# Block attention over cached pages woven into two other stages of a decoder layer, memory attention with router tiles, and an expert loop with new buffers

**Profile.** The page is one execution under the profiler, slowest core; times in us unless marked ns, Lnnn a source line. Parts: engine busy times, 40 slices in busy tenths (PEclk is TensorE's granted clock), DMA queues, the critical chain, the costliest instruction groups (busy, mean ns, idle before and its releaser), DMA issues. The chain is left out here.

```text
span 3008.0 us, 36979 instructions; the slowest of 8 cores (2938.1 to 3008.0 us)
## 1 busy us (share of the span) xinstructions
PE 1543.5 (51%) x11188; PEld 899.3 (30%) x11188; DVE 978.4 (33%) x2282; ACT 737.0 (24%) x1469; POOL 519.2 (17%) x550
## 2 busy tenths in 40 slices
PE   4946555466544421112112995656654366666550
PEld 2512222253322221111111442322332144445440
DVE  2423343332555420000000432444334532233238
ACT  3544455502323210000000220132225021112113
POOL 0000000000000034434441000100000244444430
PEclk9966566557555555555555997866655588888875
DMA  9430000043000058887876104400242077777649
GB/s 178 162 52 1 1 1 1 5 106 49 1 1 1 1 84 129 131 132 114 131 138 100 23 1 147 87 19 1 70 141 77 10 141 149 142 158 144 144 122 322
DMA packets 138715, 256.96 MB, mean 85 GB/s; under 512 B 35310, under 2 KB 68718, under 8 KB 131360
## 3 DMA queue, kind: packets, MB, share of 16 engines
q0 software_dynamic: 83776, 164.27, 30.9%
q1 hardware_dynamic: 54752, 90.33, 9.7%
HBM read 459.02 MB, written 69.74 MB: 176 GB/s over the span
## 5 line engine op out<-in xcount | busy, mean ns | idle before, releaser
L1036 POOL DMA_INDIRECT kv<-cache_kv,idx x256 | 240.5, 940 | 672.4 <-SPq L123 392.3
L1048 PE MATMUL ps<-qT,kv 128*128 128x8 bf16 x1024 | 58.2, 168 | 278.3 <-DMA kv<-cache_kv,idx 186.2
L2140 DVE COPY yst<-ps 128x512 f32<-128x512 f32 (+1 forms) x192 | 125.6, 683 | 158.7 <-DMA y_scr<-yst,lst 111.9
L1118 DVE TENSOR_TENSOR RA<-RA,E 128x32 bf16<-128x32 bf16 x16 | 3.1, 192 | 490.3 <-ACT RA L1112 490.3
L491 PE MATMUL ps<-xnT,whg 128*128 128x512 bf16 (+1 forms) x480 | 121.1, 426 | 71.6 <-ACT h_qs L588 43.9
L871 PE MATMUL ps<-RA,pT 128*128 128x129 bf16 x576 | 86.7, 306 | 111.3 <-DVE pT L978 75.7
L1111 ACT ACTIVATE raw<-ps 128x512 bf16<-128x512 f32 x16 | 9.6, 597 | 511.9 <-remote 450.9
L1048 PEld LDWEIGHTS ps<-qT,kv 128*128 128x128 bf16 x1024 | 44.9, 105 | 291.0 <-issue 290.7
L1878 PE MATMUL ps<-RA,hT 128*128 128x512 bf16 (+1 forms) x176 | 62.7, 485 | 111.9 <-DVE yst L2140 106.4
L2149 DVE TENSOR_TENSOR hT<-ps,sgl 128x384 bf16<-128x384 f32 x64 | 31.4, 491 | 225.1 <-PE ps L1878 149.1
L1758 POOL DMA_INDIRECT y_scr<-yst,lst x96 | 94.4, 983 | 55.5 <-DVE yst L2140 31.8
(11 more groups left out here) (340 smaller groups left out, 3463.6 us busy)
## 6 DMA issues: line engine op xcount, KB each, us to landing
RA<-w_experts POOLq DMA_DIRECT2D x22, 1536.0 KB
wb<-w_experts POOLq DMA_DIRECT2D x10, 1536.0 KB
xt<-xall SPq DMA_DIRECT2D x17, 512.0 KB
xres<-xall SPq DMA_DIRECT2D x4, 2048.0 KB
mst<-cache_mem_k SPq DMA_DIRECT2D x32, 256.0 KB, 2.7
mst<-cache_mem_v SPq DMA_DIRECT2D x32, 256.0 KB
ya<-y_scr SPq DMA_DIRECT2D x8, 1024.0 KB, 11.9
yb<-y_scr SPq DMA_DIRECT2D x8, 1024.0 KB, 14.5
```

The lines of the kernel that those rows point to most:

```text
L1036: pool.indirect_dma_start(out=kv[:, n % KVR, :], out_offset=None, in_=ckv_d, in_offset=bass.IndirectOffsetOnAxis(idx[:, n:n + 1], 0)).then ...
L1048: i_ = pe.matmul(SC[i % 2][:, cc:cc + TS], lhsT=kv[:, n % KVR, h * 128:(h + 1) * 128], rhs=qT[:, h, 2048 + i * TS:2048 + (i + 1) * TS], st ...
L2140: dve.tensor_copy(out=yst[b % 3][0:rows, hf * 512:(hf + 1) * 512], in_=PS[6 + v % 2][0:rows, :]).then_inc(h_ys, 1)
```

**Starting point.**

| what | value |
|---|---|
| time, median of 3 runs | 2998.68 us (2985.56 to 3006.23) |
| profiled execution, its own time | 3009.09 us |
| its span on the slowest core | 3008.0 us |
| spans of the 8 cores | 2938.1 to 3008.0 us |
| TensorE busy, matmuls | 1543.5 us (51%) |
| VectorE / ScalarE / GpSimd busy | 978.4 / 737.0 / 519.2 us |
| data moved by the DMA queues | 256.96 MB in 138715 packets |
| HBM read / written | 459.02 / 69.74 MB |

**Task.**

```python
h = rmsnorm(x, norm_mix) @ w_in                      # 1024 -> 5632 columns
hq, hf, hi, hg, mq, mk, mv, ga, gb = jnp.split(h, IN_SPLITS, axis=-1)
oa, s_new = hgrn2_branch(hq, hf, hi, hg, lb, hg_norm, s0)   # 4 heads, state 128x128
k_all = k_new if k_past is None else jnp.concatenate([k_past, k_new], axis=1)
ob = moba_attention(heads(mq), k_all, v_all, q_pos, rel_table)
merged = sigmoid(ga) * (oa @ w_branch_a) + sigmoid(gb) * (ob @ w_branch_b)
x = x + merged @ w_mix_out
xq = (rmsnorm(x, norm_xattn) @ w_xq)
x = x + memory_attention(xq, mem_k, mem_v) @ w_xo    # 4 heads, 256 memory tokens
xf = rmsnorm(x, norm_ffn)
x = x + hier_moe(xf, ...)   # group = top-1 of 4, expert = top-2 of 8 in it, hidden 256

# hgrn2: S_t = diag(f_t) S_(t-1) + k_t v_t^T, o_t = S_t^T q_t, f = lb + (1 - lb) sigmoid(hf)
# moba: each query scores the mean key of each past block of 256 tokens, keeps the top 3
#       and its own block (causal), and runs softmax attention with a relative bias over them
```

**Modification.** The pages stage no longer exists. Its steps for each page, and for each sample of 16 pages, are functions that TensorE, ScalarE and VectorE call from inside prompt attention (hooks 0 to 127) and the recurrent stage (hooks 128 to 265), which now comes second. The gathers start in the first stage, go into a ring of 23 buffers, and each waits until the third one before it has landed. Query weights, gate weights, mix weights and memory tiles are loaded one stage earlier. Prompt attention has three score buffers and sums short rows of blocks in PSUM; the recurrent stage works on all four heads at once and on groups of 256 tokens, computes its values' projection itself, and takes the samples' states in as four large tiles laid out by head. The samples' memory keys come from the host transposed, and each sample is worked on between two units of the prompt's memory attention, with the router's norm, transpose and logits of one tile. In the last stage the one-hot lists are made in four batches, the right half of each expert output is copied by ScalarE, there are six output buffers (NYS), and a unit's scatter is issued ahead of the next weight load.

```diff
-KVR = 24
+KVR = 21
...
+    HOOKS = NS * 16 + 10
+    HC = 128
+    KV0 = 8
+    PACE = 3
+    KVR = 23
+    pos_kv = (nc.sbuf_usable_end - KVR * 2048) // 64 * 64
+    ar.pos = pos_kv
+    kv = ar.take("kv", [128, KVR, 1024], BF16)
...
+    def page_gather(n):
+        if n >= KVR:
+            pool.wait_ge(d_vd, (n - KVR) // 8 + 1)
+        if n >= PACE:
+            pool.wait_ge(d_pg[(n - PACE) % KVR], 16 * ((n - PACE) // KVR + 1))
+        pool.indirect_dma_start(out=kv[:, n % KVR, :], out_offset=None, in_=ckv_d,
+                                in_offset=bass.IndirectOffsetOnAxis(idx[:, n:n + 1], 0)).then_inc(d_pg[n % KVR], 16)
+
+    def gathers_before(hook):
+        n = 0
+        while n < NS * 16 and (n < KVR or 16 * ((n - KVR) // 16 + 1) + 3 + (n - KVR) // 8 % 2 < hook):
+            n += 1
+        return n
...
+    def pe_hook(n):
+        i, pg = divmod(n, 16)
+        if i >= 1:
+            if pg == 1:
+                pe_gates(i - 1)
+            if pg == 2:
+                pe_spread(i - 1)
+            if pg == 3:
+                pe_values(i - 1, 0)
+            if pg == 4:
+                pe_values(i - 1, 1)
+            if pg == 5:
+                pe_den(i - 1)
+        if n < NS * 16:
+            pe_scores(n)
...
+    def act_hook(n):
+        i, pg = divmod(n, 16)
+        if pg == 0 and i >= 1:
+            act.wait_ge(d_qk, i)
+            if i >= 2:
+                act.wait_ge(d_gt, i - 1)
+                act.wait_ge(d_den, i - 1)
+            act.activation(out=raw[:], in_=SC[:, :], func=AF.Copy).then_inc(d_raw, 1)
+            act.activation(out=PTs[:], in_=SC[:, :], func=AF.Exp, scale=SCALE).then_inc(d_ex, 1)
...
+        pool.dma_start(out=wq[:], in_=wv[:, :, 2048:2560]).then_inc(c_wq, 16)
+        pool.wait_ge(a_idx, 1)
+        for n in range(KV0):
+            page_gather(n)
...
+    def hooks_C(u):
+        return range(HC * u // NCU, HC * (u + 1) // NCU)
...
     def pool_C():
-        wv = w_in.rearrange("(k p) c -> p k c", p=128)
-        pool.dma_start(out=wq[:], in_=wv[:, :, 2048:2560]).then_inc(c_wq, 16)
+        for n in range(KV0, gathers_before(HC) - 7):
+            if n == KVR - 4:
+                pool.wait_ge(c_q, 20)
+            page_gather(n)
...
             i_.then_inc(c_pv, 1)
-            if nb == b:
-                for qi in range(2):
-                    f = fin_of[u] * 2 + qi
-                    pe.wait_ge(c_fin, 2 * f + 2)
-                    if f >= 2:
-                        pe.wait_ge(c_ob, f - 1)
-                    else:
-                        pe.wait_ge(c_owne, 4)
-                    pe.transpose(out=PSB[6 + qi][:, 0:128], in_=obt[qi][:], identity=ident_bf[:]).then_inc(c_ot, 1)
+            if u - 2 in last_of:
+                turn(last_of.index(u - 2))
+            for n in hooks_C(u):
+                pe_hook(n)
...
+    def hooks_B(t, quarter):
+        a = HC + 8 * t + 2 * quarter
+        return range(a, a + 2)
...
+        n0 = gathers_before(HC) - 7
+        for c, c0 in ((3, 1024), (0, 0), (2, 1536)):
+            pool.dma_start(out=whg[:, :, c * 512:(c + 1) * 512], in_=wv[:, :, c0:c0 + 512]).then_inc(b_w[c], 16)
+            if c == 3:
+                for n in range(n0, n0 + 3):
+                    page_gather(n)
+        for n in range(n0 + 3, NS * 16):
+            page_gather(n)
+        pool.wait_ge(d_vd, 2 * NS)
+        for c, (o0, o1) in enumerate(EC):
+            pool.dma_start(out=wg[:, :, o0:o1], in_=wv[:, :, 3584 + o0:3584 + o1]).then_inc(e_wa[c], 16)
+            pool.dma_start(out=wg[:, :, 1024 + o0:1024 + o1], in_=wv[:, :, 4608 + o0:4608 + o1]).then_inc(e_wb[c], 16)
...
+        for t in range(16):
+            g, ti = divmod(t, 2)
+            nxt = fills0(g + 1) if ti == 0 else fills1(g + 1)
+            m = len(nxt) // 2
+            fill(("kt", t, 0))
+            scores_B(t)
+            for n in hooks_B(t, 0):
+                pe_hook(n)
+            if t >= 1:
+                fill(("ms", t - 1, 0))
+            for key in nxt[:m]:
+                fill(key)
+            o_own(t)
+            inter(t, 0)
+            update(t, 0)
+            for n in hooks_B(t, 1):
+                pe_hook(n)
+            for key in nxt[m:]:
+                fill(key)
+            update(t, 1)
+            for n in hooks_B(t, 2):
+                pe_hook(n)
+            inter(t, 1)
+            for n in hooks_B(t, 3):
+                pe_hook(n)
+        t = 16
+        fill(("kt", t, 0))
...
+        for h in H4:
+            pe.wait_ge(b_s0[h], 16)
+            pe.wait_ge(b_vm, h + 1)
+            for i in range(NS):
+                q = h * NS + i
+                i_ = pe.matmul(OB(t)[:, h * 128 + i * TS:h * 128 + (i + 1) * TS], lhsT=S0[:, h, i * 128:(i + 1) * 128],
+                               rhs=Qt32[:, h, i * TS:(i + 1) * TS], start=False, stop=True, skip_group_check=True)
+                if q == 4 * NS - 1:
+                    i_.then_inc(b_so, 1)
+                g32 = (i // 8) * 64
+                if q >= 8 and q % 4 == 0:
+                    pe.wait_ge(b_sn, q - 4)
+                elif q == 0:
+                    pe.wait_ge(b_R, 128)
+                pe.matmul(US[q // 4 % 2][:, (q % 4) * 128:(q % 4) * 128 + 128], lhsT=KT[0][g32:g32 + 64, h * 128:(h + 1) * 128],
+                          rhs=vm[h % 2][g32:g32 + 64, i % 8, :], start=True, stop=True,
+                          skip_group_check=True).then_inc(b_u, 1)
+        fill(("ms", 16, 0))
+
...
+        pe.wait_ge(g_w, 16)
+        pe.wait_ge(g_one, 1)
+        tr(0)
+        xq(0)
+        for k in range(1, 5):
+            tr(k)
+        xq(1)
+        for g in range(4):
+            for h in H4:
+                m = 4 * g + h
+                if h == 0:
+                    qk(m)
+                s_scores(m)
+                if h < 3:
+                    qk(m + 1)
+                if m >= 5:
+                    pe.wait_ge(g_x1, min(m + 5, NTILE))
+                    if m >= 13:
+                        pe.wait_ge(r_xf, m - 5)
+                    turn_f(m - 5, PSB[0])
+                pv(m)
+                if g < 3:
+                    tr(first_of(g + 2) + h)
+                if m >= 6:
+                    pe.wait_ge(s_ex, m + 1)
+                    if m == 6:
+                        pe.wait_ge(r_wr, 32)
+                    logits(m - 6, LG)
+                s_values(m)
+            if g == 0:
+                pe.wait_ge(g_wo, 16)
+            pe.wait_ge(g_xa, 4 * g + 4)
+            if g < 3:
+                pe.wait_ge(g_xqT, 4 * g + 8)
+            xo(list(range(4 * g, 4 * g + 4)), xaT, 8 * g)
+            if g < 3:
...
         for u in range(len(UNITS)):
-            if u + 3 < len(UNITS):
+            if u % 2 == 1 and u + 3 < len(UNITS):
                 gather(u + 3)
             if u >= 1:
                 kind, k = UNITS[u - 1]
+                scatter(u - 1)
+                if kind == 0 and u + 4 < len(UNITS):
+                    gather(u + 4)
                 if kind == 0 and k + 3 < 32:
                     pool.wait_ge(h_dn, 2 * B_OF[u])
                     load_expert(k + 3)
                 if kind == 1 and k + 2 < 32:
                     pool.wait_ge(h_dn, 2 * B_OF[u])
                     load_over(k + 2)
-                scatter(u - 1)
         scatter(len(UNITS) - 1)
 
...
+        def evict_r(u):
+            kind, k = UNITS[u]
+            for j, rows in BLOCKS[kind]:
+                b = B_OF[u] + j
+                act.wait_ge(h_dn, 2 * b + 2)
+                if b >= NYS:
+                    act.wait_ge(h_sc[b % NYS], 16 * (b // NYS))
+                act.activation(out=yst[b % NYS][0:rows, 512:1024], in_=PS[7][0:rows, :], func=AF.Copy).then_inc(h_yr, 1)
...
-                for hf in range(2):
-                    v = 2 * b + hf
-                    dve.wait_ge(h_dn, v + 1)
-                    if b >= 3 and hf == 0:
-                        dve.wait_ge(h_sc[b % 3], 16 * (b // 3))
-                    dve.tensor_copy(out=yst[b % 3][0:rows, hf * 512:(hf + 1) * 512],
-                                    in_=PS[6 + v % 2][0:rows, :]).then_inc(h_ys, 1)
+                dve.wait_ge(h_dn, 2 * b + 1)
+                if b >= NYS:
+                    dve.wait_ge(h_sc[b % NYS], 16 * (b // NYS))
+                dve.tensor_copy(out=yst[b % NYS][0:rows, 0:512], in_=PS[6][0:rows, :]).then_inc(h_yl, 1)
 
...
+        for c, (j0, j1) in enumerate(OHC):
+            n = j1 - j0
+            if c >= 2:
+                dve.wait_ge(h_ls, c - 1)
+            dve.tensor_tensor(out=ohE[c % 2][:, 0:n, :], in0=io_bf[:, 0:NB].unsqueeze(1).to_broadcast([128, n, NB]),
+                              in1=scol[:, j0:j1].unsqueeze(2).to_broadcast([128, n, NB]), op=ALU.is_equal).then_inc(h_oh, 1)
+            dve.tensor_tensor(out=ohA[c % 2][:, 0:n, :], in0=io_bf[:].unsqueeze(1).to_broadcast([128, n, 128]),
+                              in1=ssl[:, j0:j1].unsqueeze(2).to_broadcast([128, n, 128]), op=ALU.is_equal).then_inc(h_oh, 1)
```

(144 more changed lines are left out.)

2099 lines of the change are left out of this document (1041 added, 1058 removed).

**Predicted.** Stages end at barriers and several wait on one resource, so page transfers fit under stages that hardly move data; 530 - 80 + 60 + 30 + 130 + 55 + 20 + 35 + 80 = 860 off 2999, about 2140; predicted 2120 us, range 1990 to 2250.

**Effect.** Faster: a run takes 33.4% less time than it did.

The changed kernel takes 1997.33 us (median of 4 runs, 1983.63 to 2049.35), the kernel before on the same chip 2992.12 us (2971.02 to 3006.23): ratio 0.666, 95% interval 0.660 to 0.673. The profiled execution took 2004.47 us, its slowest core spans 2003.4 us. The ratio leaves out executions in which one half of the cores ran slower than in the others, as that of 2049.35 us; the other three took 1983.63, 1990.19 and 2004.47 us. The forecast was 2120 us, 1990 to 2250.

What follows compares the result with a forecast made beforehand.

Steps and rivals of the forecast that it cites:

- The pages stage goes: Pages stage: its 419 us of DMA time fits into 910 us of other stages, so its 530 us go.
- 80 us come back: Stages that take in the pages: 98 us of page matmuls and their waits return in part, 80 us added.
- 60 us off the recurrent stage: Recurrent stage: batched heads and whole-group sample states take 60 us off, net of the values' product moved in.
- First stage: First stage: it loses the recurrent values' product and its late start, 30 us less.
- Weights loaded ahead: Weight loads: loading weights ahead saves 35 us.
- Memory attention with the samples woven in: Sample cross attention, 190 us of serial small steps: woven into the prompt part, 130 us less.
- Router tiles moved and lists in batches: Last stage: router tiles leave it, 55 us less; lists built in four batches, 20 us less.
- Expert loop: Experts, 465 us: six output buffers and earlier scatters remove part of the scatters' chain time, 80 us less.
- The way to the other side: Page gathers: three in flight at 22 us each need 1,800 us, about 3050 us in all; slower had chance 0.03.

**Why the forecast held, and which of its terms did not.**

**Main cause.** The sum forecast 860 us less and 995 were measured; the time, 1997 us, is within the range, 7 us from its lower edge. The largest part is 672 us by the stages' times: the pages stage is gone and the two stages that took its work in were rewritten. Weaving and rewriting have about equal shares, and each was shown by a run. With the page work put back in a block of its own behind prompt attention and nothing else touched, the kernel took 2347 us: weaving is worth 350 of the 995 us (327 by a second set of runs of the changed kernel, 2020 us; 298 by the stages, 502 + 208 + 374 = 1084 us against 786). In that run prompt attention took 208 us where it had taken 394 before the change, and the recurrent stage 374 where it had taken 520: rewriting the two stages is worth 332 us, with no page function in them. The other 42 of the 672 us are the block itself, 502 against 544 us: 23 of its gathers are issued ahead of it.

**The pages stage goes: right.** The forecast reasoned that 419 us of DMA work fit under two stages that moved hardly any data. As a stage of 544 us the pages are gone, and DMA is busy 71% and 67% in the two stages now. It counted on 910 us of room; the rewritten stages alone offer 582, and the fit was not free, as the next term shows.

**"80 us come back": too small.** This term is one of the two that failed. The forecast added 80 us for the pages' matmuls and their waits inside the other stages. With the gathers and all page functions left out the kernel took 1817 us, so the woven pages still cost 180 us; the traces have 330 + 456 = 786 us for the two stages with pages and 208 + 374 = 582 without. The forecast reasoned from the page matmuls (98 us before) and the waits that they bring, and not that the transfers can outlast the units that they are tied to. In prompt attention the pages come at 2.1 us each (104 gathers in 218 us, as fast as when they run alone, 233 in 479 us), so its loop with 128 pages takes 250 us and not the 145 of its own work. These two rows of core 3 are the loop before and after the first buffers come free (columns: TensorE, its weight loads, VectorE, ScalarE and GpSimd busy, granted clock, DMA share, GB/s):

```profile
209.00:240.00 31.00, 24.70 (x324) 18.81 (x325) 21.98 (x75) 18.31 (x34) 0.81 (x1) 0.72 0.01 2
240.00:459.30 219.30, 150.26 (x1809) 107.09 (x1807) 115.89 (x385) 83.28 (x154) 98.58 (x104) 0.55 0.80 124
```

For its first 31 us the ring is full and nothing is moved; then 104 gathers set the pace. That the loop follows the transfers is seen where they came at other rates: with each gather's wait for the third one before it (the pacing) taken out, the next stage's first product started at 439 us on core 5, which got 148 GB/s, and at 555 on core 3, which got 100; with the pacing, on the same chip, it was 466 at 128 GB/s and 481 at 123. How much of this the transfers take directly, and how much through the lower clock of a TensorE that waits (0.58 in this loop, 0.89 in the one without pages), was not taken apart. The recurrent stage pays 82 us (456 against 374) at a slower 2.7 us a page and 67% DMA. There GpSimd waited 110 us for buffers that TensorE had still to free and 97 us for the third gather before, and TensorE's own waits put down to a page are 6 us (12 on core 3), so the transfers are not shown to be its limit; what of the 82 us is strict order and what matmuls was not tried.

**"60 us off the recurrent stage", none off prompt attention: far too small.** That is the other term that failed: the rewriting took 146 us and 186 us off. For attention the cause was tried, on the kernel with the pages as a block of their own. With each result read in its own unit again (scores one ahead, transposes, copy and sums at once), the loop went from 145 to 280 us with the same operations; before the change it had taken about 320. So 135 of some 175 us come from reading results one to four units later (a unit is one head with 256 queries and 256 keys); the other 40 are left to fewer operations and a third score buffer, which were not taken apart. The forecast did say that these stages stand in waits between TensorE, ScalarE and VectorE, but it used the waits only as room for the pages and gave attention no term for making them shorter. The row of the loop before the change, on core 3 (columns as above):

```profile
760.00:1075.00 315.00, 154.77 (x937) 93.07 (x936) 162.82 (x621) 95.21 (x201) 0.00 (x0) 0.50 0.00 1
```

TensorE was busy about half the time at 0.50 of its clock, and VectorE 163 of 315 us: no engine filled the loop. The lag shortened both parts of TensorE's time: its matmuls, 144 us at a clock of 0.55 without the lag, took 99 at 0.89 with it, and its idle time fell from 136 to 49 us. The granted clock of the loop rose from 0.50, the lower level of 1.2 GHz throughout, to 0.89, mostly the level of 2.4 GHz, as TensorE's gaps closed. The Trainium skill says the same (TensorE: Matmul & The Clock Gate, What's actually happening): the clock gate gives half or full rate by how busy TensorE has been; the two levels agree with the rows, and the loop without lag fell back to 0.55. What shortened the recurrent stage to 374 us was not taken apart: batched heads, groups of 256 tokens and state tiles stay together there.

The two errors offset: 100 to 124 us too little cost for the pages, and 272 us too little gain from the rewriting. By the stages' times the balance is 860 + 14 (the pages stage was 544 us, not 530) + 272 - 124 - 17 (the other stages) = 1005 us. That the total came within the range is in part luck.

**The other stages: 350 forecast, 333 measured.** First stage 30 and 20. Weights loaded ahead 35 and 53 (gates 22, mix 31). Memory attention with the samples woven in 130 and 109, the latter with the router tiles inside it. Router tiles moved and lists in batches 75 and 65. Expert loop 80 and 89. The final combination, not forecast to change, took 3 us more.

**The expert loop: size right, reason open.** The forecast put the 80 us on buffers and earlier scatters. Output scatters had 7% of the chain that ended last and have none of its first places now. But with the scatter issued behind the weight loads again and the six buffers kept, the traced loop took 457 us, 20 more than another kernel with the new order on the same chip (437), and 405 and 451 were measured for the changed kernel on two others. Two runs with the scatter behind took 2009 and 2017 us, not clearly above the changed kernel's (six of eight at 1984 to 2022, the others 2049 and 2065); three others took 2091 to 2097, and no trace shows why. So the order is not shown to be worth much. What six buffers and the copy shared with ScalarE give apart wasn't tried.

**The way to the other side**, that three gathers in flight starve the ring at 22 us a landing, did not occur: pages came every 2.1 us with the pacing, so three in flight landed in about 6 us each (an estimate, 3 x 2.1). The opposite was true: with the pacing taken out the kernel took 2143 us, 146 more than the changed kernel's 1997 and 123 more than its 2020 on another chip.

**What to carry to other kernels.**

Before adding up what a merge of two stages hides, ask of each stage alone what its waits are: a stage whose engines are each half busy can be shortened by reading results some units later, and that gain can be large (135 us of one loop here; all the rewriting of the two stages gave 332, about what the merge hid). When transfers are woven under compute, compare the time of the transfers with the work of the units that they are tied to, stage by stage: spreading 128 pages over a loop of 145 us cost 105 us there, 31 us until the first buffers came free and then 219 us for 104 gathers at 2.1 us. And when all cores move data at once, look at all of them: the time is the slowest core's.

**What was not expected of the hardware.**

Eight cores that issued gathers as fast as their buffers allowed did not get equal shares. Without pacing cores 0 to 3 moved 100 to 104 GB/s while cores 4 to 7 moved 137 to 148; with at most three gathers in flight all eight moved 123 to 128 in the same stretch of prompt attention on the same chip, and the total is no lower (1005 GB/s against 4 x 102 + 140 + 148 + 145 + 137 = 979). Limiting what each core has in flight made core 3 114 us faster up to the gates and core 5 28 us slower, on that chip. It is not shown to move more in all: in the kernel before, also without pacing, cores 0 to 3 moved 127 to 140 GB/s and cores 4 to 7 144 to 148 in the pages stage, 1118 together, against 127 to 129 and 1023 together where the paced pages ran as a block of their own. There the slowest core got the same 127. The Trainium skill says that the two cores of a pair share the bandwidth of their memory (HBM Reference, Specifications (TRN2)); here, without pacing, the cores differ between the two halves of the chip and by 4 to 8% inside a half, and no run here has one core of a pair idle. Why the first half loses was not tried.
